# Hybrid encoder layer with 32 experts on one Trainium2 core: gate-up weights in 32 KB rows, the projections' banks in the order of the picks, and the last loads in finer pieces

**Profiler page.** The page is one execution under the profiler, slowest core; times in us unless marked ns, Lnnn a source line. Parts: engine busy times, 40 slices in busy tenths (PEclk is TensorE's granted clock), DMA queues, the critical chain, the costliest instruction groups (busy, mean ns, idle before and its releaser), DMA issues.

```text
span 1018.7 us, 12239 instructions
## 1 busy us (share of the span) xinstructions
PE 972.9 (96%) x4610; PEld 415.3 (41%) x4610; DVE 207.2 (20%) x503; ACT 124.7 (12%) x269; POOL 100.1 (10%) x184
## 2 busy tenths in 40 slices
PE   9999999999999898998989899999999999898997
PEld 5755534343434343443434343343434343332432
DVE  1484321121212121101212111101212121101212
ACT  1052010101111111100110111101111101100111
POOL 0100101010101010010101001010101010010000
PEclk9999999999999899999999999999999999999999
DMA  8995999999999999999999999999999999999996
GB/s 316 277 429 193 388 427 420 429 426 430 427 428 431 427 428 430 426 431 428 427 431 425 421 421 428 430 427 427 429 427 428 430 428 428 428 430 428 428 424 270
DMA packets 36085, 417.83 MB, mean 410 GB/s; under 512 B 4588, under 2 KB 6268, under 8 KB 11364
## 3 DMA queue, kind: packets, MB, share of 16 engines
q1 hardware_dynamic: 35728, 417.25, 97.8%
q10 hardware_dynamic: 340, 0.34, 0.1%
HBM read 416.52 MB, written 1.06 MB: 410 GB/s over the span
## 4 chain that ended last, share of the span: by engine, by line
PE 61%; DMA 35%; SPq 1%; DVE 1%; issue 1%; POOL 0%; ACT 0%; DVEq 0%
PE bank L1207 22%; DMA gu<-in_w_gate_up_dram 18%; DMA dn<-in_w_down_dram 17%; PE bank L1260 16%; PE bank L1173 5%; PE bank L1236 4%; PE bank L1045 3%; PE bank L1247 3%; PE bank L964 1%; PE bank L1276 1%; PE bank L965 1%; PE bank L988 1%; SPq L251 1%; DMA w_in_sb<-in_w_in_dram 1%; PE bank L1294 0%
## 5 line engine op out<-in xcount | busy, mean ns | idle before, releaser
L1207 PE MATMUL bank<-gu,xe 128*64 128x512 f32 x2032 | 445.9, 593 | 17.1 <-DMA gu<-in_w_gate_up_dram 17.1
L1207 PEld LDWEIGHTS bank<-gu,xe 128*64 128x64 f32 x2032 | 151.0, 137 | 304.9 <-issue 273.1
L1260 PE MATMUL bank<-dn,ae 128*64 128x512 f32 x992 | 229.0, 613 | 21.3 <-DMA dn<-in_w_down_dram 21.0
L857 DVE TENSOR_TENSOR guf<-bank,b_gu 128x512 f32<-128x512 f32 x64 | 44.0, 687 | 697.3 <-PE bank L1247 697.3
L1260 PEld LDWEIGHTS bank<-dn,ae 128*64 128x64 f32 x992 | 71.1, 140 | 157.5 <-issue 140.2
L463 ACT ACTIVATE gu_sb<-bank 128x512 f32<-128x512 f32 x64 | 38.2, 597 | 417.8 <-PE bank L1207 401.1
L419 POOL COPY pick_now<-picks 128x4 f32 (+2 forms) x47 | 8.8, 187 | 775.2 <-PE bank L1294 762.6
L1236 PE MATMUL bank<-y_sb,scatter 64*128 64x512 f32 x248 | 70.0, 641 | 0.0
L1173 PEld LDWEIGHTS bank<-hot,x_sb 128*128 128x128 f32 x480 | 57.7, 196 | 11.4 <-issue 11.4
L1173 PE MATMUL bank<-hot,x_sb 128*128 128x128 f32 x480 | 60.5, 285 | 0.0
L1247 PEld LDWEIGHTS bank<-const,gu_sb 128*128 128x128 f32 x256 | 35.7, 209 | 48.8 <-ACT gu_sb L463 25.9
(11 more groups left out here) (161 smaller groups left out, 342.1 us busy)
## 6 DMA issues: line engine op xcount, KB each, us to landing
gu<-in_w_gate_up_dram SPq DMA_DIRECT2D x127, 2048.0 KB, 26.9
dn<-in_w_down_dram SPq DMA_DIRECT2D x61, 2048.0 KB, 20.6
w_in_sb<-in_w_in_dram SPq DMA_DIRECT2D x8, 384.0 KB, 7.6
gu<-in_w_down_dram SPq DMA_DIRECT2D x3, 1024.0 KB, 30.8
w_in_sb<-in_w_in_dram SPq DMA_DIRECT2D x8, 256.0 KB, 7.8
w_out_sb<-in_w_out_dram SPq DMA_DIRECT2D x1, 2048.0 KB, 13.2
w_out_sb<-in_w_out_dram SPq DMA_DIRECT2D x2, 1024.0 KB, 13.3
dn<-in_w_down_dram SPq DMA_DIRECT2D x2, 1024.0 KB, 7.5
```

The costliest lines, as they stand in the source:

```text
L857: nc.vector.tensor_tensor(guf[:, :].rearrange("p (j c s) -> p j c s", j=2, c=4), T, bias, ALU.add).then_inc(turned_read, 1)
L1207: ins = mm(bank[n // 2][SLOTS * (n % 2):SLOTS * (n % 2 + 1), :].rearrange("q (m c) -> q m c", c=4), xe[:, 2 * k + r, p, :], by_part[:, r, ...
L1260: ins = mm(bank[3][SLOTS * n:SLOTS * (n + 1), :], ae[:, u, r % 2, r // 2, :], dn[u][:, r * D + n * HALF:r * D + (n + 1) * HALF], start=u = ...
```

**Timings so far.**

- median of 3 runs: 1022.02 us (1019.81 to 1022.03)
- profiled execution, own time: 1020.74 us
- its span in the profile: 1018.7 us
- TensorE busy: 972.9 us (96%)
- VectorE, ScalarE, GpSimd busy: 207.2, 124.7, 100.1 us
- DMA: 417.83 MB, mean 410 GB/s
- SyncE's queue, share of the 16 DMA engines' span: 97.8%
- chain of waits, by engine: TensorE 61%, DMA 35%

**Task.**

```python
def reference(x, ...):                       # x: 1 x 256 x 1024, float32
    h = rmsnorm(x, norm1)
    z = h @ w_in                             # Fourier group | q | k | v
    y_fourier = fourier_mixer(u, w_fourier)
    y_attn = windowed_gqa(q, k, v, sinks, rel_bias)
    mix = concat([rmsnorm(y_fourier, g_fourier_out), rmsnorm(y_attn, g_attn_out)])
    x = x + mix @ w_out
    h2 = rmsnorm(x, norm2)
    return x + moe_ffn(h2, ...)

def moe_ffn(h, w_router, b_router, w_gate_up, b_gate_up, w_down, b_down):
    # top 4 of 32 experts for each of the 256 tokens, softmax over the chosen logits
    # for each expert: gu = xb @ w_gate_up[e] + b_gate_up[e]      (1024 x 2048 float32, 8 MB)
    #   g = min(gu[:, ::2], 7); up = clip(gu[:, 1::2], -7, 7)
    #   act = g * sigmoid(1.702 * g) * (up + 1)
    #   y = act @ w_down[e] + b_down[e]                           (1024 x 1024 float32, 4 MB)
    # each y is weighted by its gate and added to its token
```

**Patch.**

- `w_gate_up` is seen as 2 units of an expert with 128 rows of 32 KB, where it was 4 with rows of 16 KB. In the loops one DMA brings 4 MB into a slot of 32 KB per partition (`next_units`), once both halves of the slot are used. At the beginning, in the middle round `MIXED` and in the last round the halves are still loaded apart.
- `x_sb` lies under the fourth gate-up buffer now, and the residual sums go to a new buffer `x2`, in the order in which the picks read them (r, p in place of p, r). The projections with `w_out` write their PSUM banks in that order, in steps of four columns' groups, so that VectorE reads the banks and `x2` without steps. `begin_sums` turns the order back.
- The loads of the first stage are issued in another order, the biases of the down projection among them; the first freed buffer is refilled in two halves, the first as soon as 4 matmuls of the first unit are done (`first_gu`).
- The last expert's second gate-up unit is loaded by rows, and the third and fourth by halves of the columns, both first halves first. TensorE follows in that order (`last_units`); `turn` of the first half stands before the fourth unit's second half, and `gates_by_slot` before the second `turn`.
- The last sums are done tile by tile, ScalarE copies one half of each and VectorE the other, and three output DMAs take the place of four.

```diff
-    gu = [sb(f"gu{q}", [UNIT], F32, 16 * q) for q in range(GU_RING)]
+    gu_slot = [sb(f"gu_slot{q}", [2 * UNIT], F32, 32 * q) for q in range(GU_SLOTS)]
+    gu = [gu_slot[q // 2][:, q % 2 * UNIT:(q % 2 + 1) * UNIT] for q in range(GU_RING)]
+    ch_w = sb("ch_w", [G, 2, FC], F32, 185.5)
-    x_sb = sb("x_sb", [NT, D], F32, 185.5)
+    x_sb = sb("x_sb", [NT, D], F32, 56)
+    x2 = sb("x2", [NT, D], F32, 185.5)
...
-    w_gu_v = w_gate_up[0].rearrange("e (k p r) n -> e k p (r n)", p=P, r=2)
+    w_gu_v = w_gate_up[0].rearrange("e (u p r) n -> e u p (r n)", p=P, r=4)
-    def load_gu(sp, e, k, slot):
-        sp.dma_start(gu[slot][:, :], w_gu_v[bass.ds(e, 1), k].rearrange("a p n -> (a p) n")).then_inc(gu_in[slot], 16)
+    def load_gu(sp, e, k, part):
+        done = gu_in if k % 2 else gu_first
+        rows = w_gu_v[bass.ds(e, 1), k // 2].rearrange("a p n -> (a p) n")
+        sp.dma_start(gu[part][:, :], rows[:, k % 2 * UNIT:(k % 2 + 1) * UNIT]).then_inc(done[part // 2], 16)
+    def load_gu_unit(sp, e, u, slot):
+        sp.dma_start(gu_slot[slot][:, :], w_gu_v[bass.ds(e, 1), u].rearrange("a p n -> (a p) n")).then_inc(gu_in[slot], 16)
...
+    def x2_rows(t, h):
+        return x2[:, t, h * HALF:(h + 1) * HALF].rearrange("n (r p) -> n r p", r=4)
...
-        sp.wait_ge(s["pq_ps"], 2)
-        for k in range(2, GU_UNITS):
-            load_gu(sp, 0, k, k)
+        load_gu(sp, 0, 2, 2)
         sp.wait_ge(s["four_ps"], 2)
-        sp.dma_start(b_gu_rows[0:2 * E, :], b_gate_up[0].rearrange("e (a n) -> (e a) n", a=2)).then_inc(bgu_in, 16)
+        sp.dma_start(bias_rows_sb[0:2 * E, :], b_gate_up[0].rearrange("e (a n) -> (e a) n", a=2)).then_inc(bgu_in, 16)
+        sp.dma_start(bias_rows_sb[B_DOWN, :], b_down[0]).then_inc(bdown_in, 16)
         sp.wait_ge(s["projf_ps"], 2 * NT)
         load_gu(sp, 1, 0, GU_UNITS)
+        sp.wait_ge(s["xf_done"], 2 * NT)
+        load_gu(sp, 0, 3, 3)
         sp.wait_ge(s["pv_ps"], 2)
         load_gu(sp, 1, 2, GU_UNITS + 2)
         sp.wait_ge(s["proj_ps"], 2 * NT)
...
+        def next_units(g, p):
+            for u in range(GU_UNITS // 2):
+                sp.wait_ge(gu_used, 2 * GU_UNITS * g + (GU_UNITS * p + 2 * u + 2))
+                load_gu_unit(sp, (2 * g + (p + 2)) % E, u, 2 * p + u)
+        def first_gu():
+            sp.wait_ge(gu_row_used, 1)
+            sp.dma_start(gu[0][:, 0:2 * D], w_gu_v[2, 0][:, 0:2 * D]).then_inc(gu_row_in, 16)
+            sp.wait_ge(gu_used, 1)
+            sp.dma_start(gu[0][:, 2 * D:4 * D], w_gu_v[2, 0][:, 2 * D:4 * D]).then_inc(gu_first[0], 16)
...
-        last_pair = load_count(sp, 0)
-        next_gu(0, 0)
+        first_gu()
+        next_gu(0, 0, range(1, GU_UNITS))
...
-                next_gu(g, p)
+                next_units(g, p)
                 next_dn(g, p)
-        sp.wait_ge(s["bgu_ps"], 1)
-        sp.dma_start(b_down_sb[0:E, :], b_down[0]).then_inc(bdown_in, 16)
...
-                next_gu(g, p)
+                next_units(g, p)
...
-        next_gu(last_but_one, 1, range(GU_UNITS - 1))
-        sp.wait_ge(gu_used, 2 * GU_UNITS * last_but_one + 2 * GU_UNITS)
-        for a, done in enumerate((last_gu_in, gu_in[GU_RING - 1])):
-            sp.dma_start(gu[GU_RING - 1][:, :].rearrange("p (r n) -> p r n", r=2)[:, :, a * D:(a + 1) * D],
-                         w_gu_v[E - 1, GU_UNITS - 1].rearrange("p (r n) -> p r n", r=2)[:, :, a * D:(a + 1) * D]).then_inc(done, 16)
+        next_gu(last_but_one, 1, range(1))
+        sp.wait_ge(gu_used, 2 * GU_UNITS * last_but_one + (GU_UNITS + 2))
+        for r in range(2):
+            sp.dma_start(gu[GU_UNITS + 1][:, 2 * D * r:2 * D * (r + 1)], w_gu_v[E - 1, 0][:, UNIT + 2 * D * r:UNIT + 2 * D * (r + 1)]).then_inc(last_row_in[r], 16)
+        for a in range(2):
+            for k in range(GU_UNITS // 2, GU_UNITS):
+                sp.wait_ge(gu_used, 2 * GU_UNITS * last_but_one + (GU_UNITS + k + 1))
+                sp.dma_start(gu[GU_UNITS + k][:, :].rearrange("p (r n) -> p r n", r=2)[:, :, a * D:(a + 1) * D],
+                             w_gu_v[E - 1, 1].rearrange("p (r n) -> p r n", r=4)[:, 2 * k - 4:2 * k - 2, a * D:(a + 1) * D]).then_inc(last_gu_in[2 * a + k - GU_UNITS // 2], 16)
         for q in range(LAST_DN):
             sp.wait_ge(gu_used, 2 * GU_UNITS * last_pair + (q + 1))
             if q < LAST_DN - 1:
-                sp.dma_start(gu[q][:, 0:2 * D], w_dn_v[E - 1, q // 2][:, q % 2 * 2 * D:(q % 2 + 1) * 2 * D]).then_inc(gu_in[q], 16)
+                sp.dma_start(gu[q][:, 0:2 * D], w_dn_v[E - 1, q // 2][:, q % 2 * 2 * D:(q % 2 + 1) * 2 * D]).then_inc(last_dn_in[q], 16)
                 continue
-            sp.dma_start(gu[q][:, 0:D], w_dn_v[E - 1, 1][:, 2 * D:3 * D]).then_inc(gu_in[q], 16)
-            sp.dma_start(gu[q][:, D:2 * D], w_dn_v[E - 1, 1][:, 3 * D:4 * D]).then_inc(last_dn_in, 16)
-        for t in range(NT):
-            sp.wait_ge(final_sb[0], t + 1)
-            sp.dma_start(out[0, t * P:(t + 1) * P, 0:HALF], out_sb[:, t, 0:HALF]).then_inc(y_out[0], 16)
-        sp.wait_ge(final_sb[1], 1)
-        sp.dma_start(out[0, 0:P, HALF:D], out_sb[:, 0, HALF:D]).then_inc(y_out[0], 16)
-        sp.wait_ge(y_out[0], 16 * (NT + 1))
+            sp.dma_start(gu[q][:, 0:D], w_dn_v[E - 1, 1][:, 2 * D:3 * D]).then_inc(last_dn_in[q], 16)
+            sp.dma_start(gu[q][:, D:2 * D], w_dn_v[E - 1, 1][:, 3 * D:4 * D]).then_inc(last_half_in, 16)
+        for h in range(2):
+            sp.wait_ge(final_sb[h], 1)
+        sp.dma_start(out[0, 0:P], out_sb[:, 0, :]).then_inc(y_out[0], 16)
+        sp.wait_ge(final_sb[0], 2)
+        sp.dma_start(out[0, P:SEQ, 0:HALF], out_sb[:, 1, 0:HALF]).then_inc(y_out[0], 16)
+        sp.wait_ge(y_out[0], 16 * 2)
         sp.wait_ge(y_out[1], 16)
...
-            copy(out_sb[:, t, 0:HALF], acc(t, 0)[:, :]).then_inc(final_sb[0], 1)
-        a.wait_ge(last_scat[1], NT)
-        copy(out_sb[:, NT - 1, HALF:D], acc(NT - 1, 1)[:, :]).then_inc(final_sb[0], 1)
-        a.wait_ge(final_sb[0], NT + 1)
+            a.wait_ge(last_rows, t + 1)
+            copy(out_sb[:, t, HALF:D], acc(t, 1)[:, :]).then_inc(final_sb[1], 1)
+        a.wait_ge(final_sb[1], NT)
...
-                xs = x_sb[:, t, h * HALF:(h + 1) * HALF]
-                nc.vector.scalar_tensor_tensor(out=xs, in0=bank[4 + 2 * t + h][:, :], scalar=rstdf[:, t:t + 1], in1=xs,
+                nc.vector.scalar_tensor_tensor(out=x2_rows(t, h), in0=bank[4 + 2 * t + h][:, :].rearrange("n (r p) -> n r p", r=4), scalar=rstdf[:, t:t + 1],
+                                               in1=x_sb[:, t, h * HALF:(h + 1) * HALF].rearrange("n (p r) -> n r p", r=4),
                                                op0=ALU.mult, op1=ALU.add).then_inc(s["xf_done"], 1)
...
-                xs = x_sb[:, t, h * 512:(h + 1) * 512]
-                nc.vector.scalar_tensor_tensor(out=xs, in0=bank[4 + 2 * t + h][:, :], scalar=rstda[:, t:t + 1], in1=xs,
+                xs = x2_rows(t, h)
+                nc.vector.scalar_tensor_tensor(out=xs, in0=bank[4 + 2 * t + h][:, :].rearrange("n (r p) -> n r p", r=4), scalar=rstda[:, t:t + 1], in1=xs,
...
-                ins = mm(bank[4 + 2 * t + h][:, :], mix_t[:, k, t * P:(t + 1) * P], w_out_sb[:, k, h * 512:(h + 1) * 512],
+                ins = mm(bank[4 + 2 * t + h][:, :].rearrange("n (r p) -> n p r", r=4), mix_t[:, k, t * P:(t + 1) * P],
+                         w_out_sb[:, k, h * HALF:(h + 1) * HALF].rearrange("k (p r) -> k p r", r=4),
...
-            return x_sb[:, t, :].rearrange("n (q p r) -> n q r p", p=P, r=2)[:, k // 2, k % 2]
+            return x2[:, t, k * P:(k + 1) * P]
...
-            mm(acc(t, h)[:, :], ident, x_sb[:, t, h * HALF:(h + 1) * HALF], start=True, stop=False, skip_group_check=True)
+            mm(acc(t, h)[:, :].rearrange("n (p r) -> n r p", r=4), ident, x2[:, t, h * HALF:(h + 1) * HALF].rearrange("n (r p) -> n r p", r=4),
+               start=True, stop=False, skip_group_check=True)
...
-                slot = GU_UNITS * p + k
-                pe.wait_ge(gu_in[slot], 16 * g + 16)
-                by_part = gu[slot][:, :].rearrange("q (r a m h c) -> q r a h m c", r=2, a=2, h=2, c=4)
+                slot = 2 * p + k // 2
+                if k % 2 == 0 and parts:
+                    pe.wait_ge(gu_first[slot], 16 * parts)
+                else:
+                    pe.wait_ge(gu_in[slot], 16 * g + 16)
+                by_part = gu[GU_UNITS * p + k][:, :].rearrange("q (r a m h c) -> q r a h m c", r=2, a=2, h=2, c=4)
                 for r in range(2):
                     for n in range(4):
                         ins = mm(bank[n // 2][SLOTS * (n % 2):SLOTS * (n % 2 + 1), :].rearrange("q (m c) -> q m c", c=4), xe[:, 2 * k + r, p, :],
                                  by_part[:, r, n // 2, n % 2], start=k == 0 and r == 0, stop=k == GU_UNITS - 1 and r == 1)
                         if k == GU_UNITS - 1 and r == 1 and n == 1:
                             ins.then_inc(gu_half, 1)
+                    if first and k == 0 and r == 0:
```

(135 more changed lines are left out.)

31 lines of the change are left out of this document (14 added, 17 removed).

**Outcome.** About level: a run takes 0.2% less time than it did.

| | before | with the change |
|---|---|---|
| median | 1021.2 us (13 runs, 1019.49 to 1022.03) | 1019.29 us (13 runs, 1016.14 to 1020.56) |
| ratio to the kernel before | | 0.998, 95% interval 0.9973 to 0.9987 |
| profiled execution, own time | 1020.74 us | 1020.42 us |
| its span | 1018.7 us | 1018.4 us |

The change saves 2 us of 1021, where 5 were forecast. In the last set of measurements it saved nothing that can be told from zero (ratio 0.9998, 0.9989 to 1.0007). So its worth is 0 to 2 us.

A forecast was written before the change was run, and what follows sets the result against it. The prediction took the DMA queue, full at 428 GB/s from about 115 us, to bound the kernel. Rate 3, head 0.8 and tail 1.2 made about 5 us saved: 1017 us, range 1007 to 1022, chance of faster 0.66.

The forecast's parts named there:

- slots freed in pairs keep the queue fed: DMA queue: freeing slots in pairs delays an issue by 3.6 us at most, while a load waits 26.9 us to landing.
- the larger rows are worth 3 us: Gate-up weight loads: 32 KB rows raise the stream's rate; counted as 3 us, though the line gave about 16 us.
- The straight line through the 3 KB and 16 KB rows: Per-engine row times, 141 ns and 613 ns: extended to 32 KB, saves 2.5% of 627 us, about 16 us; little trusted.
- the first buffer refilled in halves is worth 0.8 us: Head, 100 to 125 us, a 3.4 us hole: refill starts 2.7 us sooner, next buffers free as before; 0.8 us gained.
- the tail gains 1.2 us: After the last gate-up half: an earlier first turn removes about 2 of 4.7 us; down weights' landing leaves 1.2 us.
- The rival, that the stepped writes slow the w_out matmuls: Before the experts: stepped PSUM writes double the matmuls' 28.8 us, kernel about 1046 us; chance of slower 0.09.

**Why the prediction was wrong: the rate came as forecast, and TensorE could not use it.**

The forecast was a gain of 5 us; the change measured 2 us (1019.29 against 1021.2, ratio 0.998, 0.9973 to 0.9987) and in a later set of measurements none (0.9998, 0.9989 to 1.0007).

**The main cause.** The last wait for gate-up weights is now for 4 MB in place of 2 MB. In the kernel before, TensorE had 16 matmuls (3.65 us) left when expert 29's last weights came; with the change it had 32 left, and in both traces of the change they took 8.8 us in place of 7.1, since TensorE's clock fell to the 1.2 GHz level about a microsecond after the wait of 2.5 us. From there to the end no weights are waited for: TensorE works off a backlog, and the time the stream had won lies idle in the buffers. The change did cut the loads of experts 30 and 31 small, but the last long wait lay in front of expert 29. With the weights of that expert and its neighbour loaded and waited for in 2 MB halves again, and all else as changed (but for one round of TensorE's loop, written out for this), the kernel took 1018.38 us beside 1020.78 for the change itself on the same chip: 2.4 us. With that one expert alone by halves it took 1017.67 us, beside 1020.13 for the change with its projections' banks put back, which showed no effect of its own: 2.5 us by the medians, 1.8 by the means.

**The step that slots freed in pairs keep the queue fed, with no cost of the larger unit in the sum.** This is the step that failed: the cost was put at nothing, and it measured 2.4 us. The queue did stay fed, with the DMA engines full at 431 GB/s. But the step looked only at who issues the loads, not at who waits for them. A transfer twice as large ends later for its first half, and what TensorE had done meanwhile it must now do afterwards. In the loops that costs nothing, because TensorE waits for the stream in every round anyway; at the end there is no later wait to absorb it. When the kernel before was made to wait for pairs, with its slower stream, it lost only 0.8 us (ratio 1.0008, 0.9999 to 1.0017): in its trace, in which the clock held behind the last long wait, 2.9 us of later waits took the delay up. The cost appears where the stream is ahead, which is what the change was to bring.

**That the larger rows are worth 3 us.** Right in size, though by luck: the 3 us was a guess far below the only working given for it. From one round to the same place in the next it is 58.43 us with the change (877.88 to 936.31) and 58.74 before (882.03 to 940.77). Over the 12 rounds whose loads are 4 MB that is 3.7 us. In times, 32 KB rows (with one expert by halves) against 16 KB pieces of them in every load, with fine waits at the end in both, were worth 2.0 us (1017.67 against 1019.67 us on one chip). The straight line through the 3 KB and 16 KB rows, which gave 16 us, was far off, and rightly not trusted: two loads of 2 MB with 16 KB rows take the same as one of 4 MB with 32 KB rows but for 0.08 us in 9.8 us (3.7 us over 48 loads). The Trainium skill, page "DMA: Bandwidth & Descriptors", section "Where 436 GB/s comes from", puts the ceiling of a core's 16 ports at 435.2 GB/s. By that an estimate would have bounded the gain at 1.7% of the 627 us that all gate-up loads take at 428 GB/s, 10 us, where the line promised 16. The traces agree with that ceiling: no stretch of 200 us in any kernel here ran above 432 GB/s, though stretches of a few us come out higher (440 GB/s from 938.5 to 942 us with the change). The same section of the Trainium skill says that for transfers between HBM and SBUF the HBM side, at about 358 GB/s, binds. The weights here came from HBM at 428 to 431 GB/s, and the measurement decides.

**That the first buffer refilled in halves is worth 0.8 us.** Not shown. From 100 to 125 us the queue moved 370 GB/s with the change, as before, so the hole that this was to narrow is still there. With every gate-up load of the change by 2 MB halves, at the rate of before, expert 29's last weights were there at 940.06 in place of 940.77 us; but in the kernel before, made to wait for pairs and with its loads untouched, they were there at 940.06 too.

**That the tail gains 1.2 us.** Too much. It counted on a last expert that waits for its weights, as before, and with the change it doesn't. Down matmuls began at 1003.82 in place of 1004.39, 0.6 us sooner, in the first trace. With every gate-up load by halves the span fell by 1.1 us in all, of which 0.7 was there when expert 29's last weights came, so some 0.4 us is left for the end of the kernel: one trace against one, and an estimate.

**The rival, that the stepped writes slow the w_out matmuls.** They didn't: 596 ns each before and after. With the banks straight and VectorE stepping through them its adds of the attention half took 750 ns, as without steps. No worth of that part shows either way.

**The sum, by medians on one chip:** order of loads, head and tail -1.0 us (every load by halves, 1019.67 against 1020.72 before), longer rows -2.0, coarser waits at the end +2.5: -0.6 us (1020.13, measured with the banks straight). Each of these differences is uncertain by 1 us or more; by the means they are -0.7, -2.0 and +1.8.

**The fallen clock** is 1.7 us of the backlog (8.78 against 7.09 us for 32 matmuls). As no wait for weights follows, these 1.7 us reach the end; by that estimate they are the larger part of the 2.4 us, and the 16 matmuls more that were left are the rest. No run parts the two, and both come with the 4 MB wait. The clock doesn't fall every time: of the six waits of 2.52 to 2.54 us in front of a gate-up unit after 800 us in the two traces of the change, three were followed by slow matmuls; over all kernels here it was 8 of 16 waits of 2.5 to 2.7 us. After gate-up waits of 1.66 us or less, from 800 us on, none of the traces shows any. The kernel before has such falls as well, behind waits of 3.15 us for down weights in its middle (8.79 us for 32 matmuls at 463.63); they cost it nothing at the end, as it waits for the stream again after them. The Trainium skill, page "TensorE: Matmul & The Clock Gate", section "HAM oscillation — how this bites in real kernels", describes a kernel whose matmuls start cold after each wait for a DMA. The traces here agree that matmuls behind such a wait can run at the lower level, with a granted clock of 0.51 from 938.5 to 942 us; they differ in that half of the waits had no such effect, and in that the first matmuls behind the wait, to about 938.5 us, still ran at the full clock.

What stays open: why the executions of the kernel with one expert by halves spread from 1016.69 to 1020.87 us. The profiled one, span 1014.7 us, was the fastest, and no trace of a slow one exists. The clock may have a part in it: of the 13 executions of the change in the first set, the 6 with a mean granted clock of 0.988 or more took 1018.0 us on average, the 7 others 1019.6. And the gain of 4 us that the spans show (1018.7 to 1014.7) is 2.6 us in the ratio of the times. The traces can't settle differences of 1 us between executions, as there is one trace of each.

**What to carry to other kernels.**

A larger transfer is a coarser wait. Ask at both ends: does the queue stay fed, and how much work is left for the waiting engine when the transfer lands? In a steady stream the answer to the second doesn't matter; for the last transfers it is all that matters, so keep large units in the loop and cut the last ones small, beginning with the transfer behind which the waiting engine never waits again. When a bound resource is made faster, look for the point of the trace from which the other engine no longer waits: what the resource wins behind that point is lost.

**What the runs showed of the hardware.**

- From rows of 16 KB to rows of 32 KB the rate of a full queue hardly rises: 428 GB/s at 16 KB, 431 GB/s with two thirds of the bytes in rows of 32 KB and loads of twice the size. Reading 16 KB out of every 32 KB ran at the same 427 to 428.
- Matmuls that write PSUM in steps of 128 columns took 596 ns, as without steps, and VectorE read a bank in steps of 4 elements in the same 750 ns. The Fourier adds, which read `x_sb` in steps of 4 with the change, took 1136 ns in place of 747; they are not in the chain of work that ended last.
- About a microsecond after a wait of 2.5 us TensorE's clock may fall to half for some 3.5 us (granted clock 1.00 in the wait, 0.51 from 938.5 to 942 us), and whether it falls differs between one such wait and the next.
